# The residual stream between mixer and expert stage kept in DRAM instead of in a second SBUF buffer

**Profile.** One profiled execution on the slowest core, in us unless ns is written; L12 is line 12 of the kernel. 1 busy time (PEld: TensorE's weight loads), 2 busy tenths in 40 slices (PEclk: granted clock), 3 DMA queues, 4 the chain that ended last, 5 costly groups with the idle time before them and its releaser, 6 DMA issues.

```text
span 3315.2 us, 45198 instructions
## 1 busy us (share of the span) xinstructions
PE 2367.1 (71%) x15444; PEld 1166.6 (35%) x15444; DVE 2323.0 (70%) x6127; ACT 1452.9 (44%) x4684; POOL 1142.0 (34%) x1028
## 2 busy tenths in 40 slices
PE   8767777677775877667776677767777687775555
PEld 5453334243341434423234233433334143441111
DVE  4269745897578875798357985589757886589554
ACT  2314443345534455344443445334553345434443
POOL 0013333333343334333333333333333334334542
PEclk9688888888987988879888888888898799887777
DMA  7569999999999999999999999999999999999998
GB/s 290 180 253 420 420 421 419 419 415 420 420 418 415 411 419 385 419 420 420 420 420 419 411 420 421 420 411 406 420 420 418 413 408 421 420 416 385 418 421 336
DMA packets 203868, 1328.57 MB, mean 401 GB/s; under 512 B 24094, under 2 KB 38350, under 8 KB 49015
## 3 DMA queue, kind: packets, MB, share of 16 engines
q0 software_dynamic: 147456, 1073.81, 78.3%
q1 hardware_dynamic: 56182, 251.89, 19.1%
HBM read 1321.40 MB, written 6.51 MB: 401 GB/s over the span
## 4 chain that ended last, share of the span: by engine, by line
DMA 43%; DVE 25%; PE 21%; ACT 5%; issue 4%; POOL 2%; SPq 0%; POOLq 0%; ACTq 0%; DVEq 0%
DMA ringbuf<-in_p_uv,IDX 39%; DVE ringbuf L1663 11%; PE PS L875 9%; DMA WB<-in_p_wi 3%; PE PS L655 3%; POOL ringbuf L526 2%; PE PS L842 2%; DVE I L1574 2%; PE PS L811 1%; ACT v_th L1205 1%; DVE BC L1574 1%; DVE T L1572 1%; ACT DIAG L1217 1%; DVE B L1572 1%; ACT v_w L1210 1%
## 5 line engine op out<-in xcount | busy, mean ns | idle before, releaser
L526 POOL DMA_INDIRECT ringbuf<-in_p_uv,IDX x1024 | 1141.8, 1115 | 2142.0 <-PE PS L875 1755.6
L875 PE MATMUL PS<-ringbuf,DIAG 64*64 64x512 f32 x8192 | 1285.6, 754 | 777.9 <-ACT DIAG L1217 752.0
L1663 DVE SCALAR_TENSOR_TENSOR ringbuf<-ringbuf,H 128x1024 f32<-128x1024 f32 x1024 | 1234.8, 1222 | 642.1 <-DMA ringbuf<-in_p_uv,IDX 639.2
L875 PEld LDWEIGHTS PS<-ringbuf,DIAG 64*64 64x64 f32 x8192 | 310.5, 157 | 1481.2 <-ACT DIAG L1217 1024.3
L1202 ACT ACTIVATE v_sq<-v_y 128x2 f32<-128x2 f32 x512 | 104.2, 203 | 1438.9 <-DVE ringbuf L1663 1438.5
L1210 ACT ACTIVATE v_w<-v_th,v_g 128x1 f32<-128x1 f32 x1024 | 340.6, 379 | 49.0 <-ACT v_th L1205 1.9
L1205 ACT ACTIVATE v_th<-v_sq,v_y 128x1 f32<-128x1 f32 x1024 | 340.4, 379 | 17.2
L1217 ACT ACTIVATE DIAG<-fold,v_w 128x64 f32<-128x64 f32 x1024 | 300.5, 340 | 16.7
L842 PEld LDWEIGHTS PS<-HT,WB 128*128 128x128 f32 x1856 | 222.0, 200 | 65.4 <-issue 55.3
L842 PE MATMUL PS<-HT,WB 128*128 128x128 f32 x1856 | 232.8, 286 | 2.6 <-DMA WB<-in_p_wq 2.6
L655 PE MATMUL PS<-WB,HT 128*128 128x256 f32 (+2 forms) x816 | 173.3, 367 | 40.5 <-DMA WB<-in_p_wi 40.5
(11 more groups left out here) (275 smaller groups left out, 2247.1 us busy)
## 6 DMA issues: line engine op xcount, KB each, us to landing
WB<-in_p_wq SPq DMA_DIRECT2D x58, 1024.0 KB, 12.0
WB<-in_p_wi SPq DMA_DIRECT2D x37, 1024.0 KB, 9.2
WB<-in_p_ada SPq DMA_DIRECT2D x36, 1024.0 KB, 10.2
WB<-in_p_wo SPq DMA_DIRECT2D x30, 1024.0 KB, 9.6
ringbuf<-in_p_uv,IDX POOLq DMA_INDIRECT x1024, 18.6
WF<-in_p_ada SPq DMA_DIRECT2D x12, 1024.0 KB, 9.7
WB<-in_p_wi SPq DMA_DIRECT2D x14, 768.0 KB, 9.0
SKT<-in_p_sk SPq DMA_DIRECT2D x64, 128.0 KB, 8.6
```

The source lines that it names most:

```text
L526: pool.indirect_dma_start(out=ring[n % RING], out_offset=None, in_=table, in_offset=bass.IndirectOffsetOnAxis(ap=IDX[:, k % 2, s:s + 1], a ...
L875: mm = pe.matmul(PS[half:half + HALF, 2 * c + r, :], DIAG[r * HALF:(r + 1) * HALF, (n + q) % DIAGS, :], row[r * HALF:(r + 1) * HALF, D + c ...
L1663: dve.scalar_tensor_tensor(row, row, GELU_T, H2[:, k % 2, :], ALU.mult, ALU.mult, accum_out=Y[:, b, q:q + 1]).then_inc(dotted, 1)
```

**Old kernel.**

- median of 3 runs: 3320.48 us (3317.04 to 3325.5)
- profiled execution, its own time: 3317.04 us
- its span from first to last instruction: 3315.2 us
- mean granted TensorE clock: 0.849 of full speed
- busy: PE, VectorE, ScalarE, GpSimd: 2367.1, 2323.0, 1452.9, 1142.0 us
- DMA moved: 1328.57 MB, mean 401 GB/s
- chain that ended last: DMA 43%, DVE 25%, PE 21%, ACT 5%, issue 4%, POOL 2%

**Computes.**

```python
for l in range(DEPTH):
    mod = c_act @ w_ada[l] + b_ada[l]
    sh1, sc1, g1, sh2, sc2, g2 = jnp.split(mod, 6, axis=-1)
    h = rms_norm(x, norm1_gain[l]) * (1.0 + sc1[:, None]) + sh1[:, None]
    y = token_mixer(h, w_in[l], w_out[l], mix_gain[l], ...)
    x = x + g1[:, None] * y
    h = rms_norm(x, norm2_gain[l]) * (1.0 + sc2[:, None]) + sh2[:, None]
    x = x + g2[:, None] * peer_ffn(h, peer_wq[l], peer_subkeys[l], peer_u[l], peer_v[l])

def peer_ffn(h, wq, subkeys, u_tab, v_tab):
    # per head: scores against 2 x 128 sub-keys, top 16 of each side, top 16 of their 256 sums
    ...
    def block(args):
        xt, et, gt = args
        act = jax.nn.gelu(jnp.einsum('td,tkd->tk', xt, u_tab[et]).astype(jnp.float32))
        return jnp.einsum('tk,tkd->td', gt * act, v_tab[et].astype(jnp.float32))
```

**Change tried.** XM becomes one buffer for one tile, and a buffer XF is new in place of its second half. Once the second norm has read XM, it is stored to a DRAM tensor `xmid`; the next tile's x is then loaded into XM. `load_f` brings the stored stream back into XF, where `finish` adds the expert sum in place, and the result is stored from XF and no longer from HM. The final stores move behind the third `wi` chunk in the queue, the loads of x behind the last `wq` chunk of the tile before, and waits of HM's and XM's readers on the final store go.

```diff
--- before.py
+++ after.py
@@ -225,7 +225,8 @@
 
         ringbuf = place("ringbuf", [P, RING, 2 * D])
         MOD = place("MOD", [P, 4, D])
-        XM = place("XM", [P, 2, D])
+        XM = place("XM", [P, D])
+        XF = place("XF", [P, D])
         H2 = place("H2", [P, 2, D])
         aside = top
         HT = place("HT", [P, KD, P])
@@ -315,6 +316,7 @@
         PS = outer.enter_context(nc.psum_tensor("PS", [P, 8, 512], F32))
         toep = nc.dram_tensor("toep", (HEADS + 1, TOEP), F32, kind="Internal").ap()
         skew = nc.dram_tensor("skew", (HEADS + 1, P, TOEP + 1), F32, kind="Internal").ap()
+        xmid = nc.dram_tensor("xmid", (TILES, P, D), F32, kind="Internal").ap()
         xend = nc.dram_tensor("xend", (T, P, D), F32, kind="Internal").ap()
 
         dve_step, act_step, route_step = sem("dve_step"), sem("act_step"), sem("route_step")
@@ -329,7 +331,7 @@
         ad_dot, ad_ev, ad_mm, ad_out, ad_gain, modc = (
             sem(s) for s in ("ad_dot", "ad_ev", "ad_mm", "ad_out", "ad_gain", "modc"))
         k_act, k_dve, bw_tp, bw_ev, tab_f, tab = (sem(f"s5_{s}") for s in ("k_act", "k_dve", "bw_tp", "bw_ev", "tab_f", "tab"))
-        xm_in, xf_out = sem("xm_in"), sem("xf_out")
+        xm_in, xm_out, xf_in, xf_out = (sem(s) for s in ("xm_in", "xm_out", "xf_in", "xf_out"))
         n1_ss, n1_rs, n1_h, n1_tp, n1_ev = (sem(f"n1_{s}") for s in ("ss", "rs", "h", "tp", "ev"))
         u_ev, bu_mm, rotated, prod, y_mm, s5_y, s5_sq, s5_z, s5_th, s5_g, s5_gate, s5_yb = (
             sem(f"s5_{s}") for s in ("u_ev", "bu_mm", "rotated", "prod", "y_mm", "y", "sq", "z", "th", "g", "gate", "yb"))
@@ -412,17 +414,13 @@
             def store_f(k):
                 sp.wait_ge(x_done, k + 1)
                 dst = xend[k] if k < T else out[0, (k - T) * P:(k - T + 1) * P, :]
-                sp.dma_start(dst, HM[:, :]).then_inc(xf_out, 16)
-
-            def load_x(j):
-                if j >= 2:
-                    sp.wait_ge(x_done, j - 1)
-                if j < T:
-                    src = a["x"][0, j * P:(j + 1) * P, :]
-                else:
-                    sp.wait_ge(xf_out, 16 * (j - T + 1))
-                    src = xend[j - T]
-                sp.dma_start(XM[:, j % 2, :], src).then_inc(xm_in, 16)
+                sp.dma_start(dst, XF[:, :]).then_inc(xf_out, 16)
+
+            def load_f(k):
+                if k > 0:
+                    sp.wait_ge(xf_out, 16 * k)
+                sp.wait_ge(xm_out, 16 * (k + 1))
+                sp.dma_start(XF[:, :], xmid[k]).then_inc(xf_in, 16)
 
             sp.dma_start(ccol[:, 0, :], a["c"].rearrange("a (k p) -> p (a k)", p=P),
                          allow_slow_non_contiguous=True).then_inc(consts, 16)
@@ -437,7 +435,7 @@
             sp.dma_start(ADB[:, :], a["p_bada"]).then_inc(consts, 16)
             chunk(order[0])
             chunk(order[1])
-            load_x(0)
+            sp.dma_start(XM[:, :], a["x"][0, 0:P, :]).then_inc(xm_in, 16)
             load_s5(0)
             for i in range(2, 6):
                 chunk(order[i])
@@ -463,10 +461,8 @@
                         sp.wait_ge(n2_h, j)
                         sp.dma_start(MOD[:, 1, :], a["norm2_gain"][l, :].partition_broadcast(P)).then_inc(gb_in, 16)
                     chunk(c)
-                    if c == ("wi", j, 1):
-                        load_x(j)
-                        if j >= 2:
-                            store_f(j - 2)
+                    if c[0] == "wi" and c[2] == 2 and j >= 2:
+                        store_f(j - 2)
                 n = (t + 1) * P
                 if j == 0:
                     sp.wait_ge(skew_in, 16)
@@ -502,13 +498,31 @@
                             keys(0, i - 2)
                     keys(0, 6)
                     keys(0, 7)
+                    sp.wait_ge(n2_h, 1)
+                    sp.dma_start(xmid[0], XM[:, :]).then_inc(xm_out, 16)
                 else:
                     chunk(("wo", j, 2))
                     chunk(("wo", j, 3))
-                    for i in range(8):
+                    for i in range(2):
                         chunk(("wq", j, i))
                         keys(j, i)
+                    sp.wait_ge(n2_h, j + 1)
+                    sp.dma_start(xmid[j], XM[:, :]).then_inc(xm_out, 16)
+                    for i in range(2, 8):
+                        chunk(("wq", j, i))
+                        keys(j, i)
+                if j >= 1:
+                    load_f(j - 1)
+                if j + 1 < TILES:
+                    sp.wait_ge(xm_out, 16 * (j + 1))
+                    if j + 1 < T:
+                        src = a["x"][0, (j + 1) * P:(j + 2) * P, :]
+                    else:
+                        sp.wait_ge(xf_out, 16 * (j + 2 - T))
+                        src = xend[j + 1 - T]
+                    sp.dma_start(XM[:, :], src).then_inc(xm_in, 16)
             store_f(TILES - 2)
+            load_f(TILES - 1)
             store_f(TILES - 1)
             sp.wait_ge(xf_out, 16 * TILES)
 
@@ -969,14 +983,12 @@
                 l = j // T
                 if step == 0:
                     act.wait_ge(xm_in, 16 * (j + 1))
-                    if j >= 2:
-                        act.wait_ge(xf_out, 16 * (j - 1))
                     if j:
                         act.wait_ge(mx_tp, 2 * j)
-                    act.activation(HM[:, :], XM[:, j % 2, :], ACT.Square, accum_out=VN[:, 0:1]).then_inc(n1_ss, 1)
+                    act.activation(HM[:, :], XM[:, :], ACT.Square, accum_out=VN[:, 0:1]).then_inc(n1_ss, 1)
                 elif step == 1:
                     act.wait_ge(n1_rs, j + 1)
-                    act.activation(HM[:, :], XM[:, j % 2, :], ACT.Copy, scale=RN[:, 0:1]).then_inc(n1_h, 1)
+                    act.activation(HM[:, :], XM[:, :], ACT.Copy, scale=RN[:, 0:1]).then_inc(n1_h, 1)
                 elif step == 2:
                     if j:
                         act.wait_ge(w_done, number[("wq", j - 1, 7)] + 1)
@@ -1141,7 +1153,7 @@
                                    scale=LP[:, LP_MIX + k:LP_MIX + k + 1]).then_inc(mx_ev, 1)
                 yield at(j, 39)
                 act.wait_ge(wo_res, 4 * (j + 1))
-                act.activation(SQ[:, :], XM[:, j % 2, :], ACT.Square, accum_out=VN[:, 1:2]).then_inc(n2_ss, 1)
+                act.activation(SQ[:, :], XM[:, :], ACT.Square, accum_out=VN[:, 1:2]).then_inc(n2_ss, 1)
                 if side:
                     for _ in range(2):
                         next(side, None)
@@ -1535,7 +1547,7 @@
                         dve.wait_ge(mx_tp, 2 * (j + 1))
                     res = HM[:, cols]
                     link(dve.tensor_tensor(res, PS[:, 6 + i % 2, 0:WIDE], MOD[:, 0, cols], ALU.mult))
-                    dve.tensor_tensor(XM[:, j % 2, cols], XM[:, j % 2, cols], res, ALU.add).then_inc(wo_res, 1)
+                    dve.tensor_tensor(XM[:, cols], XM[:, cols], res, ALU.add).then_inc(wo_res, 1)
                 yield at(j, 40)
                 h2 = H2[:, j % 2, :]
                 dve.wait_ge(n2_ss, j + 1)
@@ -1543,7 +1555,7 @@
                 link(rsqrt(VN[:, 1:2], RN[:, 1:2], 1))
                 dve.wait_ge(ad_out, ada_done(l, 3))
                 dve.wait_ge(wo_res, 4 * (j + 1))
-                link(dve.scalar_tensor_tensor(h2, XM[:, j % 2, :], RN[:, 1:2], MOD[:, 1, :], ALU.mult, ALU.mult))
+                link(dve.scalar_tensor_tensor(h2, XM[:, :], RN[:, 1:2], MOD[:, 1, :], ALU.mult, ALU.mult))
                 dve.tensor_tensor(h2, h2, MOD[:, 2, :], ALU.add).then_inc(n2_h, 1)
                 yield from route(j)
 
@@ -1671,13 +1683,12 @@
 
             def finish(k):
                 dve.wait_ge(folded, k + 1)
-                if k >= 1:
-                    dve.wait_ge(xf_out, 16 * k)
+                dve.wait_ge(xf_in, 16 * (k + 1))
                 dve.wait_ge(ad_out, ada_done(k // T, 5))
                 sums = PS[:, 6:8, :]
                 link(dve.tensor_tensor(sums, sums, MOD[:, 3, :].rearrange("p (b c) -> p b c", b=2), ALU.mult))
-                dve.tensor_tensor(HM[:, :].rearrange("p (b c) -> p b c", b=2),
-                                  XM[:, k % 2, :].rearrange("p (b c) -> p b c", b=2), sums, ALU.add).then_inc(x_done, 1)
+                dve.tensor_tensor(XF[:, :].rearrange("p (b c) -> p b c", b=2),
+                                  XF[:, :].rearrange("p (b c) -> p b c", b=2), sums, ALU.add).then_inc(x_done, 1)
 
             feed = Feed(background())
             feed.upto(-1)
```

**Predicted.** DMA traffic was taken to bound the kernel. New bytes at 20.0 to 21.1 us, less 2 to 4 us for room, and 0 us for relaxed waits gave 3320.5 + 18 = 3338 us, range 3328 to 3350.

**After the run.** Change in run time: +0.83%.

| | before | after |
|---|---|---|
| median of four runs each | 3321.56 us | 3348.76 us (3344.06 to 3352.05) |
| ratio, 95% interval | | 1.0083 (1.0069 to 1.0096) |
| span of the profiled execution | 3315.2 us | 3346.8 us |
| DMA moved | 1328.57 MB | 1336.96 MB |

The change makes the kernel 27.2 us slower by the medians. The spans of the two profiled executions lie 31.6 us apart. The one of before was the fastest of its four, and the one of after reached its first gather 4.7 us later (228.0 against 223.3 us). Most of this offset is there ahead of the first new transfer, which is issued at 224.4 us: the first add into XM starts at 168.0 us before and at 172.6 us after.

A forecast was written before the change was run, and what follows sets the result against it.

The forecast's parts named there:

- DMA bounds the kernel: Around the change, DMA engines are 90% busy or more from the fourth of 40 slices on, at 411 to 421 GB/s.
- The bytes at 420 GB/s, 20.0 to 21.1 us: Eight stores and eight loads of the mid-tile stream add 8.4 MB: 20.0 us at 420 GB/s, 21.1 by queue share.
- 2 to 4 us off, because some transfers fall where the DMA engines have room: First store, perhaps one load, precede full DMA; a few transfers fall in slices at 385 to 411 GB/s: 2 to 4 us off.
- Moving the load of x and the final store costs 0 us: In SyncE's queue and at XM's readers, the relaxed waits lie off the path and new loads' latencies are covered: 0 us.
- The strongest way to the other side, 3312 us through gaps, were the ring's reuse the limit, and an earlier norm: Gathers held by ring reuse, new transfers fit gaps, earlier norm gives 1 or 2 us per tile: 3312 us; faster 0.04.

**Why the prediction was right in direction and too small in size.**

The change adds 16 transfers of 512 KB between SBUF and DRAM to a kernel that DMA bandwidth bounds, and it moves two old transfers per tile within SyncE's queue, the load of the next x and the store of the final sum. The forecast was 18 us slower, 3338 us; the kernel became 27.2 us slower, 3348.76 us, at the upper end of the range of 3328 to 3350. The bytes of the new transfers make up some 20 us of this. The main miss is the new place of the two old transfers, priced at 0 us and worth some 6.

**DMA bounds the kernel: right.** In both traces the DMA engines move about 420 GB/s through most of the 40 slices, with a busy share of 90% or more from the fourth to the last but one (the last shows 8 tenths before and 7 after).

**The bytes at 420 GB/s, 20.0 to 21.1 us: right.** This is the main cause. The changed kernel with the 16 transfers cut to 1/64 of their size, and its order and waits kept, took 3328.41 us. So the bytes make up 20.4 of the 27.2 us. Making all of them twice took 3370.22 us, another 21.5 us. And with the two old transfers put back where they were, the kernel took 3347.58 us with the sixteen whole and 3325.49 us with them cut small, 22.1 us apart. Within the noise the second 8.4 MB cost what the first did. By the Trainium skill (HBM Reference, Specifications (TRN2)) a core that streams alone gets about 425 GB/s from HBM, above its share of 358 GB/s; the trace agrees, with 420 to 421 GB/s in the full slices.

**2 to 4 us off, because some transfers fall where the DMA engines have room: no run shows it.** The measured differences, 20.4, 21.5 and 22.1 us, are those of the full rate with nothing off. But they don't exclude it: the 32 transfers between the run with small ones and the run with all made twice cost 20.6 us per sixteen, give or take 3. The first store did fall ahead of the full slices (issued at 224.4 us, where the slice of the changed kernel has 229 GB/s). The others mostly don't lie where room is. The landmark here is the SIDES copy, in which VectorE copies a finished tile's expert sums out of PSUM, once per tile. At the first six tiles the load of xmid goes out 44 to 45 us ahead of it, where 417 to 419 GB/s flow in the next 17 us, and the store of the next tile's stream 114 to 117 us ahead, where 421 to 424 GB/s flow in the next 15 us.

**Moving the load of x and the final store costs 0 us: wrong, it costs some 6 us.** This is the second cause, and the step that failed. The argument looked only at waits: behind SyncE's wait of 261.4 us for the final sum stood another, for a weight buffer; ScalarE's Square of XM sat idle for 1.9 us in all; and the load had time to land. The 1.9 us were read wrongly: they are VectorE's wait for ScalarE ahead of the second norm (2.0 us after), and ahead of the Square no idle time shows in either kernel. The slack was also less than the 20 us from the sum to the norm: the load was issued at 2619.3 us, landed within some 8.4 us, and the Square started at 2640.2 us, which leaves some 12. For the waits the conclusion is true all the same: nobody waited for the new buffer, and SyncE's wait for that weight buffer grew from 326.7 to 607.3 us as the 261.4 us went.

But in a kernel bound by bandwidth it matters also when the bytes flow. The kernel before sends these two, 1 MB per tile, 15 us behind the SIDES copy. Just behind it VectorE is busy nearly without a gap (28.4 of 30 us) with routing and dot products, and the gathers alone don't fill the pipe. The change sends the load 44 us ahead of the copy, where the pipe is full, and the store 57 us behind it, where 380 to 405 GB/s flow in the next 13 us. From 20 to 50 us behind the copy, the DMA engines then move 398 GB/s in the mean of six tiles instead of 420 (in the third tile the rate stays at 421). As an estimate, 1.05 MB over 30 us is 35 GB/s, so the two transfers are large enough for the 22 GB/s that are missing.

That the move costs time is shown with the sixteen transfers cut small in both cases: the new order took 1.0020 times the kernel before (1.0011 to 1.0029), and the old order 1.0004 (0.9995 to 1.0013). The difference is 5.3 us, give or take 4.3. In the 130 us around the copy the rate is 407 GB/s with the new order and 411 with the old, which over six tiles makes some 8 us, an estimate that fits. With the sixteen transfers whole, the old order gave 1.0066 (1.0053 to 1.0079) against 1.0083 (1.0069 to 1.0096). This is the same size, but not clear of noise. So the wait that went, which looked like waste, had also timed the transfers well.

**The strongest way to the other side, 3312 us through gaps, were the ring's reuse the limit, and an earlier norm: did not occur.** GpSimd waited for ring buffers to come free for 1755.6 us before and 1791.1 us after, and the bytes were paid in full or nearly so. The norm of the next tile starts no earlier relative to the copy: at the sixth tile its Square stands 36 us behind it in both kernels (2640.2 against 2604.4, and 2668.9 against 2632.8), as the fixed schedule has it.

What stays open is why the third tile's rate does not fall, why the 16 engines show a busy share of 0.97 to 1.00 at 384 to 396 GB/s, and how the 6 us divide between the load and the store. With only the store put back the time was 1.0075 times the kernel before (1.0061 to 1.0089), between the two orders and not distinct from either. Its trace had 414 GB/s in the mean from 20 to 50 us behind the copy, most of the way back from 398 to 420, which points to the store without showing it in time.

**What to carry to other kernels.**

Where the DMA engines are full, price added bytes at their full rate and take nothing off for gaps, unless the trace shows the transfer inside one. Then look at every transfer that the change moves in time as well as at those it adds: list its issue time against a landmark, and the GB/s of that stretch. A wait in the issuing queue can cost nothing and still hold a transfer back to where other traffic leaves room, and removing the wait then costs time.

**What the runs showed of the hardware.**

The DMA busy share hardly shows room. In the stretches behind the SIDES copy it is 1.01 to 1.02 at 415 to 420 GB/s and still 0.97 to 1.00 at 384 to 396; GB/s does show it. There is no sign that a store of 512 KB to DRAM takes more from the gathers than a load: eight stores cost 7.6 us and eight loads 12.8 us more, each uncertain by 6 to 7 us. And latency was free: the loads of XM from xend took 16.5 us to land in the changed kernel (8.5 before) and made nobody wait.
